# Masks in four 64-wide tiles and query sums in four 32-token column groups, in a hybrid attention and convolution layer on eight cores

## The chip, the cores and the metric

The kernel runs on all 8 cores of one Trainium2 chip. Each core takes 128 of the 1024 prompt frames and one of the 8 decode streams of 16 tokens, and no core talks to another. The metric is the device time of one launch in microseconds, which is that of the slowest core. TensorE (PE, its weight loads PEld), VectorE (DVE), ScalarE (ACT), GpSimd (POOL) and SyncE (SP, which issues the DMAs) run beside each other and meet at semaphores.

## The reference, cut to what matters

```
xn = rmsnorm(x)
h, gb, gc, q, k, v, g_conv, g_attn = split(xn @ w_in)
q = rmsnorm(q per head, q_norm_w);  k = rmsnorm(k per head, k_norm_w)
y_conv = gb * causal_conv3(gc * h)
s = q k^T / 8;  s = where(valid, s, -1e30)      # frame t of chunk c sees chunks c-2, c-1, c (64 frames each)
y_attn = softmax([s, sink]) without the sink @ v
x = x + (sigmoid(g_conv) * y_conv + sigmoid(g_attn) * y_attn) @ w_out
x = x + (silu(rmsnorm(x) @ w_gate) * (rmsnorm(x) @ w_up)) @ w_down
```

Two pieces matter here. The norm of q needs, for each token and each of 16 heads, the sum of 64 squares. And `valid` is a mask over 256 keys (128 before the core's frames, and its own 128) that depends only on which of the two 64-frame chunks a row is in. For decode tokens nothing is masked.

## The kernel before, in words

The weights come as a stream of units of 1 MB, `n` from 0 to `UNITS - 1`, issued by SP in order into five slots of `raw` (line 276). Units 0, 1, 3 and 4 give q, unit 2 (`U_K`) gives k, unit 5 (`U_V`) gives v. Units 6 to 25 are the convolution branch and both gates; after them come the output projection (from `U_OUT`) and the feed-forward layer, whose matmuls are lines 448 to 456. From unit 6 on ACT (line 686) and DVE (line 878) split each unit into a high and a low part, and PE multiplies with both (lines 401 and 403; one unit is 16 such pairs over two output tiles, 32 instructions on each engine row). ACT copies a part of each result out (line 709) and DVE adds the rest (line 942), which frees the PSUM banks for the unit after next (`bank_read`).

The order of the work is written out by hand. Each engine's program walks over the units, and `between(half)` puts the attention's steps between half units: after unit 5 come the sums of squares of q (`query_sums`), and from the end of unit 6 on, every three units, one of six attention steps `z`: `score(z)`, then two units later `transposes(z)`, then `values(z)`. Steps 0, 1, 3 and 4 are prompt heads, four at a time; steps 2 and 5 are the decode tokens and have no mask.

`v_unit` ends with the decode tokens' values (line 359), 64 passes whose 16 weight columns lie in four column groups of 32. `query_sums` comes right behind it. It has 8 matmuls (line 544). Each loads one tile's 128 tokens of squares (`q_sq`, 128x128) as the weights and streams 2 columns of `blockones`, which gives two heads' sums with tokens on partitions. Then 4 matmuls do the decode tokens (line 547). A float32 matmul is two passes in the trace, so there are 16 and 8 loads. ACT takes the root (lines 801, 802), DVE the reciprocal `q_rms` (line 1101), and unit 6 follows on PE without waiting for them.

`score(z)` first writes the mask into two PSUM banks with one matmul each (line 564): weights `chunk` (2 rows x 128 columns, bf16: which chunk a row is in), stream `mask` (2 rows x 512 columns, bf16). Then 8 matmuls of 64x64 with 192 columns (line 572, 16 passes in all, over `j`, `s` and `r`) add the scores onto it. `s` is the half of the partitions that holds a head, and `r` the chunk of 64 frames.

The constants come so: SP loads `mask_f` and `chunk_f` (lines 284, 285) behind unit 4, and DVE casts them to `mask` and `chunk` (lines 1151, 1152) in the turn of unit 5. PE's first `score` waits for semaphores `masks` and `cache_in`. POOL sets up constants at the start and then does the copies of the decode queries (lines 328, 330) when the last q is there.

Of the kernel before, what the change touches and what calls it, by code (L numbers as in the profile page):

```python
# [24 lines left out]
P = 128  # L25
D, SEQ, DEC_T = 1024, 1024, 16
KT = D // P
HD, NKV, GROUP = 64, 4, 4
# [122 lines left out]
def build(nc, io):  # L151
    ctx = ExitStack()
    with ctx:
        def sb(name, shape, dt=F32):
            return ctx.enter_context(nc.sbuf_tensor(name, shape, dt))

        def sem(name):
            return ctx.enter_context(nc.semaphore(name))
# [28 lines left out]
        spare = sb("spare", [P, 4])  # L187
        ones, blockones, ident = sb("ones", [P, P]), sb("blockones", [P, P]), sb("ident", [P, P])
        half_conv = sb("half_conv", [P, CONV_W * KT])
        mask_f, mask = sb("mask_f", [2, 2 * P]), sb("mask", [2, 2, 2 * P], BF16)  # L190
        chunk_f, chunk = sb("chunk_f", [2, P]), sb("chunk", [2, P], BF16)
        keys, keys_s = sb("keys", [P, 2, 2 * P]), sb("keys_s", [P, 2, P + DEC_T])
        q, q_s, q_s_sq = sb("q", [P, KT, MC]), sb("q_s", [P, 2, GROUP * DEC_T]), sb("q_s_sq", [P, 2, GROUP * DEC_T])
        x_col, q_bias, q_rms = sb("x_col", [P, 3]), sb("q_bias", [P, 3]), sb("q_rms", [P, NH + 2])
# [16 lines left out]
        small_in, cache_in = sem("small_in"), sem("cache_in")  # L211
        w_in = [sem(f"w_in{i}") for i in range(RAW)]
        first_in = [sem(f"first_in{h}") for h in range(QUARTERS)]
        consts, masks, xw_ready, x_tm_in = sem("consts"), sem("masks"), sem("xw_ready"), sem("x_tm_in")
        halo_ready = sem("halo_ready")
        w_hi, w_lo = sem("w_hi"), sem("w_lo")
# [40 lines left out]
        @block.sync  # L257
        def _(sp):

            for h in range(HALVES):  # L260
                ks = slice(HK * h, HK * (h + 1))
                sp.dma_start(x[:, ks, :], io["x"][:, ks, :]).then_inc(x_in[h], 16)
                if h == 0:
                    sp.dma_start(small[:, :], io["small"]).then_inc(small_in, 16)
                for r in range(2 * h, 2 * h + 2):
                    cols = slice(r * UW // QUARTERS, (r + 1) * UW // QUARTERS)
                    sp.dma_start(raw[:, 0, cols], io["first"][r]).then_inc(first_in[r], 16)
            for n in range(1, UNITS):
                if n >= RAW:

                    old = n - RAW
                    if old < U_SPLIT or old >= U_OUT:
                        sp.wait_ge(unit_done, old + 1)
                    else:
                        sp.wait_ge(w_lo, old - U_SPLIT + 1)
                sp.dma_start(raw[:, n % RAW, :], io["w"][n - 1]).then_inc(w_in[n % RAW], 16)
                if n == 1:
                    sp.dma_start(x_halo[:, :, :], io["x_halo"]).then_inc(halo_in, 16)
                if n == U_MIX + 4:
                    sp.dma_start(x_tm[:, :], io["x_tm"]).then_inc(x_tm_in, 16)  # L280
                if n == 4:
                    sp.dma_start(keys_s[:, :, 0:P], io["cache_k"]).then_inc(cache_in, 16)
                    sp.dma_start(cache_v[:, :], io["cache_v"]).then_inc(cache_in, 16)
                    sp.dma_start(mask_f[:, :], io["mask"]).then_inc(cache_in, 16)
                    sp.dma_start(chunk_f[:, :], io["chunk"]).then_inc(cache_in, 16)

            sp.wait_ge(k_ready, 3)
            sp.dma_start(io["k_own"], keys[:, :, P:2 * P]).then_inc(stored, 16)
            sp.dma_start(io["k_new"], keys_s[:, :, P:P + DEC_T]).then_inc(stored, 16)
            sp.wait_ge(v_copied, 3)  # L290
            sp.dma_start(io["v_own"], v[:, 1, :]).then_inc(stored, 16)
            sp.dma_start(io["v_new"], v_s[:, :]).then_inc(stored, 16)
            sp.wait_ge(tails_done, PAIRS)
            sp.dma_start(io["tails"], tails[:, :, :]).then_inc(stored, 16)
            for h in range(2):
                sp.wait_ge(y_ready, 2 * h + 1)
                sp.dma_start(io["y"][:, RW * h:RW * (h + 1)], y[:, RW * h:RW * (h + 1)]).then_inc(stored, 16)
                sp.wait_ge(y_ready, 2 * h + 2)
                cols = slice(D + P * h, D + P * (h + 1))
                sp.dma_start(io["y"][:, cols], y[:, cols]).then_inc(stored, 16)  # L300
            sp.wait_ge(stored, 16 * (5 + 4))

        @block.gpsimd
        def _(gp):
# [15 lines left out]
            for j in range(2, GROUPS):  # L320
# [2 lines left out]
            gp.wait_ge(group_ready, GROUPS - 1)  # L323
            gp.tensor_copy(same_token[:, :].rearrange("p (j c) -> p j c", c=32),
                           token_sum[:, :].unsqueeze(1).broadcast_to([P, GROUPS, 32])).then_inc(group_ready, 1)

            gp.wait_ge(heads_sq, 1 + PAIRS)
            gp.tensor_copy(q_s_sq[:, :, :].rearrange("p a (t c) -> p (a t) c", c=DEC_T), q_sq[:, :, 0:DEC_T]).then_inc(q_s_ready, 1)
# [10 lines left out]
        def _(pe):  # L339
# [198 lines left out]
            def query_sums():  # L538

                pe.wait_ge(heads_sq, 1 + PAIRS)  # L540
                pe.wait_ge(q_s_ready, 2)
                for t in range(KT):
                    at = 4 * (t // 2) + t % 2
                    pe.matmul(banks[:, 6, at:at + 3:2], q_sq[:, t, OWN0:MC], blockones[:, 0:HD + 1:HD], start=True, stop=True)
                for z in range(2):
                    for s in range(2):
                        mm = pe.matmul(banks[HD * s:HD * (s + 1), 6, NH + z:NH + z + 1], q_s_sq[:, z],
                                       blockones[:, HD * s:HD * s + 1], start=True, stop=True)
                mm.then_inc(heads_sum, 1)

            def score(z):
                a, jj = attention_unit(z)
                if z:

                    pe.wait_ge(probs_ready, z)
                else:
                    pe.wait_ge(v_copied, 3)
                    pe.wait_ge(masks, 3)
                    pe.wait_ge(cache_in, 64)
                pe.wait_ge(k_ready, 3)  # L560
                if jj is not None:
                    pe.wait_ge(bank_read, BANK_READS[QUERIES[2 * a + jj]])
                    for s in range(2):
                        pe.matmul(banks[:, 4 + s, :], chunk[:, :], mask[:, :, :].rearrange("r h k -> r (h k)"), start=True,  # L564
                                  stop=False, skip_group_check=True)

                    for j in range(2):
                        for s in range(2):
# [305 lines left out]
        def _(dve):  # L874
# [268 lines left out]
            for n in range(U_OUT):  # L1143
                for m in split_at(n, SLOTS - 2):
                    split_lo(m)
                if U_MIX < n < U_OUT and kind_of(n - 1) in ("gc", "ga"):
                    apply_gate(n - 1)
                between(2 * n)
                if n == U_V:
                    dve.wait_ge(cache_in, 64)  # L1150
                    dve.tensor_copy(mask[:, :, :], mask_f[:, :].unsqueeze(1).broadcast_to([2, 2, 2 * P])).then_inc(masks, 1)
                    dve.tensor_copy(chunk[:, :], chunk_f[:, :]).then_inc(masks, 1)
                read(n)
                if n == U_K:
                    normalize()
                if n == U_K + 1:
                    dve.wait_ge(xn_hi, 1)
                    dve.tensor_tensor(xn_parts[:, :, 1, :], x_sq[:, :, 0:MC], xn_parts[:, :, 0, :].bitcast(F32), ALU.subtract)\
                        .then_inc(xn_lo, 1)
                between(2 * n + 1)  # L1160
# [144 lines left out]
```

## Time and profile before

| what | us |
|---|---|
| median of 3 runs | 298.09 (296.90 to 299.69) |
| the profiled execution's own time | 298.69 |
| its span, slowest core (core 3) | 296.9 |
| what lies around the span | 1.8 |
| spans of the eight cores | 291.8 to 296.9 |
| PE busy on core 3 | 286.6 (97%) |
| DVE, ACT busy on core 3 | 203.8, 165.2 |

The span is from a core's first to its last instruction. "Granted clock" is the share of TensorE's full 2.4 GHz that the chip lets through: it is either 1.0, or 0.5 (1.2 GHz). A stretch that holds both shows a value between them. PE and PEld are two rows of the same engine: loads of the next weights overlap the matmuls that run.

### The profile page before, as it was taken

The numbers are of one execution on the slowest core, as the hardware profiler recorded it, in microseconds if no ns is written. First come the engines' busy times: TensorE is split into PE (matmuls) and PEld (weight loads), VectorE is DVE, ScalarE is ACT, GpSimd is POOL, SyncE is SP. The second block draws the span as 40 slices with busy tenths as digits, with TensorE's granted clock in tenths as the row PEclk, the third lists the DMA queues.
The fourth block names the chain that finished last, engine by engine and source line by source line (L and its number), as shares of the span: only waits on it lengthen the run. The fifth ranks groups of instructions, "written<-read, shape, count | busy, mean of one in ns | idle before, by whom it ended". The sixth has DMA issues, their size and how long they took to land.

```text
span 296.9 us, 6335 instructions; the slowest of 8 cores (291.8 to 296.9 us)
## 1 busy us (share of the span) xinstructions
PE 286.6 (97%) x2764; PEld 247.9 (83%) x2764; DVE 203.8 (69%) x259; ACT 165.2 (56%) x222; POOL 6.8 (2%) x24
## 2 busy tenths in 40 slices
PE   3799999999999999999999999999999999999995
PEld 2798989898989898989977888888888888777773
DVE  1362397489898888898997947676675675845631
ACT  2030657194949286948876956564565665454500
POOL 3000010000000000001200000000000000000000
PEclk9999997899999999999999999999999999999999
DMA  6999755996666746467257778787878875777701
GB/s 148 328 323 355 265 191 173 298 325 209 221 228 222 260 141 251 176 215 268 87 160 280 265 254 285 237 289 234 289 265 288 278 277 168 268 278 277 242 3 44
DMA packets 12115, 69.52 MB, mean 234 GB/s; under 512 B 1828, under 2 KB 2872, under 8 KB 4152
## 3 DMA queue, kind: packets, MB, share of 16 engines
q1 hardware_dynamic: 12088, 69.11, 68.6%
q8 instruction: 22, 0.36, 0.5%
q14 instruction: 5, 0.04, 0.0%
HBM read 68.14 MB, written 0.97 MB: 233 GB/s over the span
## 4 chain that ended last, share of the span: by engine, by line
PE 95%; DMA 3%; SPq 1%; DVE 0%; issue 0%; DVEq 0%
PE banks L401 20%; PE banks L448 13%; PE banks L456 12%; PE banks L449 11%; PE banks L450 11%; PE banks L403 8%; PE banks L393 4%; DMA raw<-in_first 3%; PE banks L381 3%; PE banks L354 2%; PE banks L370 1%; PE banks L607 1%; PE banks L593 1%; PE banks L572 1%; PE banks L434 1%; PE banks L564 1%
## 5 line engine op out<-in xcount | busy, mean ns | idle before, releaser
L878 DVE TENSOR_TENSOR w_parts<-raw,w_parts 128x2048 fp32r<-128x2048 f32 x57 | 130.5, 2297 | 14.0 <-ACT w_parts L686 13.8
L686 ACT ACTIVATE w_parts<-raw 128x2048 fp32r<-128x2048 f32 x57 | 109.3, 1918 | 48.6 <-DMA raw<-in_w 48.6
L401 PE MATMUL banks<-xn_parts,w_parts 128*128 128x292 f32 x320 | 84.0, 352 | 0.0
L403 PE MATMUL banks<-xn_parts,w_parts 128*128 128x146 f32 x320 | 75.3, 235 | 0.0
L401 PEld LDWEIGHTS banks<-xn_parts,w_parts 128*128 128x128 f32 x320 | 62.3, 195 | 2.0 <-issue 1.4
L403 PEld LDWEIGHTS banks<-xn_parts,w_parts 128*128 128x128 f32 x320 | 63.3, 198 | 0.0
L448 PE MATMUL banks<-w_parts,x_parts 128*128 128x512 f32 x88 | 36.2, 411 | 0.0
L449 PE MATMUL banks<-w_parts,x_parts 128*128 128x512 f32 x88 | 34.4, 391 | 0.0
L450 PE MATMUL banks<-w_parts,x_parts 128*128 128x512 f32 x88 | 34.3, 390 | 0.0
L456 PEld LDWEIGHTS banks<-raw,x_s 128*32 128x32 f32 x704 | 20.3, 110 | 3.9 <-issue 3.9
L456 PE MATMUL banks<-raw,x_s 128*32 128x128 f32 x704 | 23.2, 274 | 0.0
L448 PEld LDWEIGHTS banks<-w_parts,x_parts 128*128 128x128 f32 x88 | 16.5, 188 | 5.1 <-issue 2.2
L450 PEld LDWEIGHTS banks<-w_parts,x_parts 128*128 128x128 f32 x88 | 16.5, 188 | 3.7
L449 PEld LDWEIGHTS banks<-w_parts,x_parts 128*128 128x128 f32 x88 | 16.6, 188 | 2.8
L448 PE MATMUL banks<-w_parts,hid_parts 128*128 128x512 f32 x44 | 18.0, 410 | 0.0
L449 PE MATMUL banks<-w_parts,hid_parts 128*128 128x512 f32 x44 | 17.4, 395 | 0.0
L450 PE MATMUL banks<-w_parts,hid_parts 128*128 128x512 f32 x44 | 17.4, 395 | 0.0
L370 PE MATMUL banks<-xw,raw 128*128 128x146 f32 x32 | 8.9, 465 | 6.8 <-DMA raw<-in_first 6.8
L812 ACT ACTIVATE probs<-banks,soft,q_rms 128x256 f32<-128x256 f32 x16 | 8.8, 562 | 11.1 <-DVE soft L1130 11.1
L370 PEld LDWEIGHTS banks<-xw,raw 128*128 128x128 f32 x32 | 7.8, 332 | 7.5 <-DMA raw<-in_first 7.5
L1025 DVE SCALAR_TENSOR_TENSOR hid<-banks,rms,silu 128x512 f32<-128x512 f32 (+1 forms) x6 | 4.2, 706 | 13.8 <-ACT silu L770 13.8
L393 PEld LDWEIGHTS banks<-xw,raw 128*128 128x128 f32 x96 | 13.1, 200 | 0.2
(172 smaller groups left out, 316.5 us busy)
## 6 DMA issues: line engine op xcount, KB each, us to landing
raw<-in_w SPq DMA_DIRECT2D x62, 1024.0 KB, 5.6
raw<-in_first SPq DMA_DIRECT2D x4, 256.0 KB, 6.9
x_tm<-in_x_tm SPq DMA_DIRECT2D x1, 640.0 KB, 9.5
x<-in_x SPq DMA_DIRECT2D x2, 292.0 KB, 5.8
x_halo<-in_x_halo SPq DMA_DIRECT2D x1, 512.0 KB, 11.7
out_y<-y SPq DMA_DIRECT2D x2, 256.0 KB, 2.7
keys_s<-in_cache_k SPq DMA_DIRECT2D x1, 128.0 KB
cache_v<-in_cache_v SPq DMA_DIRECT2D x1, 128.0 KB
```

Source lines behind the costliest of these rows:

```text
L370: mm = pe.matmul(pair(0)[:, t, 0:MC], block_of(0, 2 * k + t), xw[:, k, S0:], start=(k == 0), stop=(k == KT - 1))
L381: mm = pe.matmul(pair(U_K)[:, t, 0:XC], block_of(U_K, 2 * k + t), xw[:, k, :], start=(k == 0), stop=(k == KT - 1))
L393: mm = pe.matmul(pair(n)[:, t, 0:MC], block_of(n, KT * t + k), xw[:, k, S0:], start=(k == 0), stop=(k == KT - 1))
L401: pe.matmul(out[:, 0:2 * width], block_of(n, i, 0), parts[:, k, :, :].rearrange("p e c -> p (e c)"), start=first, stop=last, skip_group_ch ...
L403: return pe.matmul(out[:, 0:width], block_of(n, i, 1), parts[:, k, 0, :], start=False, stop=last, skip_group_check=True)
L448: pe.matmul(banks[:, bank, :], high, w_parts[:, m, 0, cols], start=first, stop=last, skip_group_check=True)
L449: pe.matmul(banks[:, bank, :], high, w_parts[:, m, 1, cols], start=False, stop=last, skip_group_check=True)
L450: return pe.matmul(banks[:, bank, :], low, w_parts[:, m, 0, cols], start=False, stop=last, skip_group_check=True)
L456: mm = pe.matmul(banks[32 * j:32 * (j + 1), bank, c0:c0 + P], tokens, raw[:, n % RAW, at:at + P], start=first, stop=last, skip_group_check ...
L686: act.activation(w_parts[:, m % SLOTS, 0, :], raw[:, n % RAW, :], ACT.Copy).then_inc(w_hi, 1)
L812: act.activation(probs[:, h, :], scores[:, h, :], ACT.Exp, bias=soft[:, 1, h:h + 1], scale=q_rms[:, 8 * a + 4 * jj + h:8 * a + 4 * jj + h ...
L878: dve.tensor_tensor(w_parts[:, m % SLOTS, 1, :], raw[:, n % RAW, :], w_parts[:, m % SLOTS, 0, :].bitcast(F32), ALU.subtract).then_inc(w_lo, 1)
```

## The change

The mask's and the chunk's two rows are loaded twice, to partitions 0 and 1 and to partitions 64 and 65, of tiles that now have 128 partitions. POOL fills both bf16 tiles with zeros at the end of its constants (new semaphore `zeroed`), and DVE casts the four small pieces into them. In `score(z)` the mask of each bank is added by two matmuls of 64 rows x 64 columns in place of one of 2 rows x 128 columns: four of 512 columns for each `z`. In `query_sums` the 128 tokens of each tile go in four matmuls of 32 tokens, each in its own column group: 32 matmuls in place of 8, each still with 2 streamed columns.

```diff
-        mask_f, mask = sb("mask_f", [2, 2 * P]), sb("mask", [2, 2, 2 * P], BF16)
-        chunk_f, chunk = sb("chunk_f", [2, P]), sb("chunk", [2, P], BF16)
+        mask_f, mask = sb("mask_f", [P, 2 * P]), sb("mask", [P, 2, 2 * P], BF16)
+        chunk_f, chunk = sb("chunk_f", [P, P]), sb("chunk", [P, P], BF16)
...
-                    sp.dma_start(mask_f[:, :], io["mask"]).then_inc(cache_in, 16)
-                    sp.dma_start(chunk_f[:, :], io["chunk"]).then_inc(cache_in, 16)
+                    for s in range(2):
+                        sp.dma_start(mask_f[HD * s:HD * s + 2, :], io["mask"]).then_inc(cache_in, 16)
+                        sp.dma_start(chunk_f[HD * s:HD * s + 2, :], io["chunk"]).then_inc(cache_in, 16)
...
+            gp.memset(mask[:, :, :], 0.0).then_inc(zeroed, 1)
+            gp.memset(chunk[:, :], 0.0).then_inc(zeroed, 1)
...
-                    pe.matmul(banks[:, 6, at:at + 3:2], q_sq[:, t, OWN0:MC], blockones[:, 0:HD + 1:HD], start=True, stop=True)
+                    for g in range(4):
+                        tokens = slice(OWN0 + 32 * g, OWN0 + 32 * (g + 1))
+                        pe.matmul(banks[32 * g:32 * (g + 1), 6, at:at + 3:2], q_sq[:, t, tokens], blockones[:, 0:HD + 1:HD],
+                                  start=True, stop=True)
...
-                    pe.wait_ge(masks, 3)
-                    pe.wait_ge(cache_in, 64)
+                    pe.wait_ge(masks, 5)
+                    pe.wait_ge(cache_in, 96)
...
-                        pe.matmul(banks[:, 4 + s, :], chunk[:, :], mask[:, :, :].rearrange("r h k -> r (h k)"), start=True,
-                                  stop=False, skip_group_check=True)
+                        half = slice(HD * s, HD * (s + 1))
+                        for r in range(2):
+                            rows = slice(HD * r, HD * (r + 1))
+                            pe.matmul(banks[rows, 4 + s, :], chunk[half, rows], mask[half, :, :].rearrange("r h k -> r (h k)"),
+                                      start=True, stop=False, skip_group_check=True)
...
-                    dve.wait_ge(cache_in, 64)
-                    dve.tensor_copy(mask[:, :, :], mask_f[:, :].unsqueeze(1).broadcast_to([2, 2, 2 * P])).then_inc(masks, 1)
-                    dve.tensor_copy(chunk[:, :], chunk_f[:, :]).then_inc(masks, 1)
+                    dve.wait_ge(cache_in, 96)
+                    dve.wait_ge(zeroed, 2)
+                    for s in range(2):
+                        rows = slice(HD * s, HD * s + 2)
+                        dve.tensor_copy(mask[rows, :, :], mask_f[rows, :].unsqueeze(1).broadcast_to([2, 2, 2 * P])).then_inc(masks, 1)
+                        dve.tensor_copy(chunk[rows, :], chunk_f[rows, :]).then_inc(masks, 1)
```

## Rows read from the trace of the kernel before

**Rows 1.** The cores: span, mean granted TensorE clock

```profile
core 0: 291.8 us, clock 1.000
core 1: 294.7 us, clock 0.993
...
core 3: 296.9 us, clock 0.988
core 4: 293.3 us, clock 0.998
```

**Rows 2.** The page's chain that ended last, by engine

```profile
PE 95%; DMA 3%; SPq 1%; DVE 0%; issue 0%; DVEq 0%
```

**Rows 3.** Timeline, core 3, PEld: start us, us, what, how many

```profile
44.57 0.91 PEld L359 LDWEIGHTS banks<-raw,xw 128*16 128x16 f32 x64 [0.33 <-issue]
...
45.59 1.86 PEld L544 LDWEIGHTS banks<-blockones,q_sq 128*128 128x128 f32 x16
...
47.46 0.37 PEld L547 LDWEIGHTS banks<-blockones,q_s_sq 128*64 128x64 f32 x8
...
48.26 0.33 PEld L401 LDWEIGHTS banks<-xn_parts,w_parts 128*128 128x128 f32 x1
...
48.72 0.33 PEld L401 LDWEIGHTS banks<-xn_parts,w_parts 128*128 128x128 f32 x1
```

**Rows 4.** Timeline, core 0, PEld, the same stretch up to the first mask

```profile
43.62 1.86 PEld L544 LDWEIGHTS banks<-blockones,q_sq 128*128 128x128 f32 x16
45.49 0.31 PEld L547 LDWEIGHTS banks<-blockones,q_s_sq 128*64 128x64 f32 x8
...
49.92 0.11 PEld L564 LDWEIGHTS banks<-mask,chunk 2*128 2x128 bf16 x2
```

**Rows 5.** Windows of 4 us, core 3: PEclk is the granted clock

```profile
core 3: us, PE busy (x) PEld busy (x) DVE busy (x) ACT busy (x) POOL busy (x), PEclk, DMA share, GB/s
...
47.00:51.00 4.00, 4.00 (x27) 3.97 (x26) 3.23 (x5) 3.68 (x8) 0.00 (x0) 0.58 0.70 255
```

**Rows 6.** Timeline, core 3, the first score step

```profile
54.98 0.11 PEld L564 LDWEIGHTS banks<-mask,chunk 2*128 2x128 bf16 x2
54.99 0.60 PE L564 MATMUL banks<-mask,chunk 2*128 2x512 bf16 x2
...
55.52 0.53 PEld L572 LDWEIGHTS banks<-keys,q 64*64 64x64 f32 x16 [0.42 <-issue]
...
56.33 0.19 PEld L401 LDWEIGHTS banks<-xn_parts,w_parts 128*128 128x128 f32 x1 [0.28 <-issue]
...
56.57 0.19 PEld L401 LDWEIGHTS banks<-xn_parts,w_parts 128*128 128x128 f32 x1
```

**Rows 7.** Timelines of ACT, DVE and PEld, core 3, unit 15 to unit 18

```profile
98.01 0.41 ACT L709 ACTIVATE part<-banks 128x292 f32<-128x292 f32 x1 [0.88 <-PE banks L403]
...
101.38 1.22 DVE L1111 TENSOR_REDUCE soft<-banks 128x4 f32<-128x1024 f32 x1
...
107.86 0.46 DVE L942 TENSOR_TENSOR whole<-banks,part 128x292 f32<-128x292 f32 x1 [0.58 <-ACT part L709]
...
108.49 0.19 PEld L401 LDWEIGHTS banks<-xn_parts,w_parts 128*128 128x128 f32 x1
```

**Rows 8.** Timeline, core 3, DVE: casts of the mask and the reciprocal behind them

```profile
47.14 0.41 DVE L1151 CAST mask<-mask_f 2x512 bf16<-2x512 f32 x1
...
48.42 0.27 DVE L1101 RECIPROCAL q_rms<-q_root 128x18 f32<-128x18 f32 x1 [0.73 <-ACT q_root L802]
```

**Rows 9.** Timelines of SP and POOL, core 3, the start

```profile
9.72 0.29 SPq L285 DMA_DIRECT2D chunk_f<-in_chunk  x1
15.71 30.34 SPq L276 DMA_DIRECT2D raw<-in_w  x6
...
0.78 0.20 POOL L306 MEMSET ones<- 128x128 f32 x1
...
39.19 0.99 POOL L328 COPY q_s_sq<-q_sq 128x128 f32<-128x128 f32 x1 [35.60 <-ACT q_sq L719]
```

More of the change, by code:

```diff
@@ L213, in build @@
         first_in = [sem(f"first_in{h}") for h in range(QUARTERS)]
+        zeroed = sem("zeroed")
         consts, masks, xw_ready, x_tm_in = sem("consts"), sem("masks"), sem("xw_ready"), sem("x_tm_in")
```

## The prediction

> **What bounds the kernel now.** I read the cores first: the spans go from 291.8 to 296.9 us, the slowest core has the lowest granted clock, and core 0 with clock 1.000 is the fastest [rows 1]. Then the chain that ended last: 95% of it is PE [rows 2], so microseconds of PE's own queue are the currency, as long as no other engine is just behind. Then PE's timeline around the two places that the diff touches.
>
> The query sums are a hole in PE's work. On core 3 the sums of squares run from 45.59 to 47.46 us [rows 3]: 16 passes, one every 0.11 us or so ((1.86 - 0.19) / 15), each of which loads 128 columns of weights to stream two. The decode sums behind them take 0.4 us more, so for 2.26 us (45.59 to 47.85, where unit 6 starts) the array streams next to nothing.
>
> On core 3 unit 6 then runs at half clock. One pair of lines 401 and 403 takes 0.46 us (48.26 to 48.72) [rows 3], against 0.24 us later (56.33 to 56.57) [rows 6], and the granted clock from 47 to 51 us is 0.58, a mix of 2.4 and 1.2 GHz [rows 5]. From the first query-sum load to the first mask's load is 54.98 - 45.59 = 9.39 us on core 3 [rows 3, 6] and 49.92 - 43.62 = 6.30 us on core 0, where the clock never fell [rows 4]. So the fall costs core 3 3.09 us. Core 1, at 0.993 [rows 1], fell for about half as long. From there to the end both cores take the same time: 296.9 - 55.0 = 241.9 us and 291.8 - 49.9 = 241.9 us [rows 1, 4, 6]. The spread of the cores is thus their start and this one fall. Core 3 without it would span 293.8 us, and core 4, which had none, spans 293.3.
>
> **The query sums.** The change makes 64 passes of 32 weight columns out of 16 passes of 128. What a pass costs depends on whether passes in different column groups overlap. Line 359 is this very form: 64 loads in four column groups in 0.91 us [rows 3], 0.013 us a pass, though each has 64 columns to stream. Line 547 loads 64 columns in two halves: 8 in 0.31 us [rows 4], about 0.03 us a pass for twice the width and half the groups, so a quarter of that, 0.007, would be the best for the new form. Bounds: 64 x 0.007 = 0.45 us and 64 x 0.013 = 0.83 us from these rows; 64 x 0.111 / 4 = 1.8 us if only the width counts and nothing overlaps; 64 x 0.111 = 7.1 us if neither does. I take 0.6 us, between the first two, since line 359 shares the groups and is held by its 64 streamed columns. From the last load of a group of line 359 to line 544 there is now a step of about 0.2 us, which 128-wide passes need and passes of the same column form should not; I count 0.15 of it as gained. The step before line 547 stays. Before: 1.87 us; after: 0.6 + 0.2 = 0.8 us; with the first step, the gain is 1.2 us, on every core.
>
> One sentence of the Trainium skill speaks against this. The page "TensorE: Matmul & The Clock Gate" (section "Wait — 56ns, not 53.3ns?") says that the starts of two matmuls are never closer than about 25 ns, however few columns they stream. By that, 64 passes take 1.6 us and the gain is 0.2 us. The trace does not agree: line 359 has a pass every 0.013 us [rows 3].
>
> **The clock.** With the gain, the stretch that streams next to nothing shrinks from 2.26 to about 1.2 us (0.8 and 0.4). In this execution the clock fell on three of eight cores, always right around the end of this stretch, and nowhere else until the end, although scores and transposes also leave gaps (0.42 and 0.28 us around one score step [rows 6]). So I expect the shorter stretch to leave the clock up. That is 3.1 us on the slowest core, and it is the largest and least certain term: if the fall comes for another reason, it is 0; if only part of the executions lose it, the median gains 1.5 (one shorter fall, as on core 1).
>
> **The masks.** Four of the six score steps have one. Now two passes of 512 columns go one after the other, and the loads of line 572 come 0.54 us after the first mask load, 0.42 of it idle on PEld [rows 6]: the 64x64 passes wait until the 2x128 ones are through. Afterwards masks and scores have one form. The 16 score passes of 192 columns need 0.81 us (55.52 to 56.33), 0.05 each, while lines 401 and 403 stream 292 + 146 columns in 0.24 us, so 192 columns alone would take 0.1 us or more [rows 6]: the four quarters of the array do run side by side. Then four mask passes cost one stream, half of 0.54, 0.27 us, and the first score loads slip under it. Bounds: 0.27 us saved and 0.42 us (all of the idle time); if the four passes ran one by one they would take 1.08 us, a loss of 0.54. I take 0.30 us saved per step.
>
> What is late next? At the step before unit 18 (`z` = 3) DVE and ACT are just behind. ACT takes the part of unit 15 when PE is done with it (98.01); the chain over DVE's conv, reduction and softmax (101.38), ACT's exponentials and the next part ends with line 942 at 107.86 + 0.46 = 108.32, and PE starts unit 18, which needs that bank, at 108.49 [rows 7]. The mask of `z` = 3 lies beside this chain, not in it, so of its 0.30 only about 0.1 stays. After `z` = 0, 1 and 4 the same lead is more than a microsecond, and chains start again from PE. Sum: 3 x 0.30 + 0.1 = 1.0 us.
>
> **What comes free.** DVE casts four pieces instead of two: 0.6 us more from 47.14, so it is done at 48.3 us, when its next instruction waits for ACT until 48.42 anyway [rows 8]. If that cover were gone it would cost DVE 0.6 us, and PE needs DVE's result only at the first score, 6 us later. SP issues two more small DMAs, at some 0.3 to 0.4 us each, behind 9.72; its next one waits for PE until 15.71 [rows 9]. POOL's fills have the size of a few of line 306 (0.2 us) and lie ahead of a wait of 35.6 us [rows 9]. The new wait for `zeroed` stands in DVE's queue ahead of unit 5's work, over 40 us after the fills. All of these I take as 0; the worst is the 0.6.
>
> **The sum.** Profiled execution: 298.69, span 296.9 (1.8 around it). 296.9 - 3.1 (clock) - 1.2 (query sums) - 1.0 (masks) = 291.6 on core 3, and core 4 comes to 293.3 - 2.2 = 291.1, so core 3 stays the slowest. Plus 1.8: **293.4 us**. The median of before, 298.09, is 0.6 below the profiled run; its three runs spread over 2.8 us, which is about the size of a fall (1.6 or 3.1), so I don't shift the forecast by the 0.6: with no falls the runs should lie closer together.
>
> **The rivals.** (1) The clock falls all the same, because what lets it fall is the whole change from wide to small passes (line 359 included) and not these 16 loads. For it: it fell on three cores and not on five with the same stretch, so there is something in it that I don't see. Against it: half of the stretch is gone. Time: 298.69 - 2.2 = 296.5 us. (2) Passes have a floor (the page's 25 ns), or overlap only in their width: 1.6 to 1.8 us for the sums and the clock as before. 298.69 - 1.0 - 0.2 = 297.5 us. Against it: line 359. (3) The four mask passes run one by one, since two write the same bank: 4 x 0.54 = 2.2 us lost instead of 1.0 gained; 293.4 + 3.2 = 296.6 us. Against it: the score passes do the same to the same banks and overlap. (4) The other side, slower: a pass with two streamed columns costs its fixed price whatever its width and group, 0.111 us as in rows 3, so 64 take 7.1 us in place of 1.8, and the hole in PE's work grows to 7.5 us on every core. 298.69 + 5.3 - 1.0 = 303.0 us with the clock down at least as long as now. It decides from 0.045 us a pass ((1.87 + 1.0) / 64) upward. Against it: 0.013 and 0.03 us a pass in the two forms nearest to it.
>
> **How the numbers follow.** Forecast 0.74, rival 1 0.10, rival 2 0.06, rival 3 0.06, rival 4 0.04. A measurement of this kernel can tell about 1% from no change, 3 us, so "faster" ends at 295.1. The forecast, with its terms at their bounds (sums 0.9 to 1.4, masks 0.8 to 1.5, clock 1.6 to 3.1, start of the cores 1 us either way), goes from 291.6 to 295.7 us and is almost always faster by over 1%; rivals 1 to 3 lie within 1%, some of rival 1 beyond it. Faster 0.76, within 1% 0.20, slower 0.04. The range takes the forecast's own and rivals 1 and 3: 291.6 to 296.8.
>
> **What would show each step.** Line 544 in 64 loads within 0.45 to 0.85 us; clock 1.000 from start to end on all eight cores, unit 6's pairs at 0.24 us throughout; lines 564 to 401 at a score step in about 1.05 us instead of 1.35, with four mask passes starting almost at once; a wait of PE for line 942 ahead of unit 18. Wrong would be: a clock under 0.99 on some core behind the query sums, line 544 over 1.6 us, or mask passes 0.2 us apart.

## The result, and the profile after

The changed kernel takes 293.01 us (median of 4 runs, 292.25 to 293.61), against 297.5 us for the kernel before beside it (4 runs, 295.76 to 299.69): a ratio of 0.9862 [0.9831, 0.9893]. The forecast was 293.4 us. In many executions of the experiments, in the kernel before as in the others, some cores ran at a granted clock of 0.81 (a third value beside the 1.0 and 0.5 of the trace before) for about half of the span; what follows uses the cores that had none of this, called undisturbed, and the time of a launch only where all eight cores were (in `e3`, `e5`, `e9` and `e10` none was).

First the cores of the profiled execution after (292.88 us), as in [rows 1].

```profile
core 3: 290.6 us, clock 0.998
core 4: 289.5 us, clock 0.998
core 5: 290.2 us, clock 1.000
core 6: 291.1 us, clock 1.000
core 7: 291.1 us, clock 0.998
```

No core is under 0.998; what is missing from 1.000 is the clock's fall at the very end of the span, which [rows 1] hold as well (core 4). Before, the spans lay 5.1 us apart; now they lie 1.6 us apart. The chain that ended last is still PE, so PE's time is still the currency:

```profile
PE 92%; DMA 4%; DVE 1%; SPq 1%; issue 0%; DVEq 0%
```

**The query sums.** PEld's timeline on core 7, to be held against [rows 3] and [rows 4]:

```profile
43.90 0.91 PEld L364 LDWEIGHTS banks<-raw,xw 128*16 128x16 f32 x64 [0.33 <-issue]
44.75 0.71 PEld L551 LDWEIGHTS banks<-blockones,q_sq 128*32 128x32 f32 x64
45.48 0.31 PEld L555 LDWEIGHTS banks<-blockones,q_s_sq 128*64 128x64 f32 x8
45.81 0.19 PEld L406 LDWEIGHTS banks<-xn_parts,w_parts 128*128 128x128 f32 x1
...
46.05 0.19 PEld L406 LDWEIGHTS banks<-xn_parts,w_parts 128*128 128x128 f32 x1
```

Four times as many loads take 0.73 us to the first decode load, in place of 1.87, and L551 starts before L364's busy time has ended; before, a step lay between the two. Behind the sums unit 6's pairs come every 0.24 us (45.81 to 46.05) and the windows show the full clock, where [rows 5] had 0.58:

```profile
core 7: us, PE busy (x) PEld busy (x) DVE busy (x) ACT busy (x) POOL busy (x), PEclk, DMA share, GB/s
...
45.00:47.00 2.00, 2.00 (x77) 1.97 (x67) 2.00 (x2) 1.91 (x6) 0.00 (x0) 1.00 0.44 78
47.00:51.00 4.00, 4.00 (x46) 3.51 (x44) 3.50 (x6) 3.94 (x7) 0.00 (x0) 1.00 0.94 299
```

**A score step.** The same view, core 7, the first score step, against [rows 6]:

```profile
49.90 0.11 PEld L575 LDWEIGHTS banks<-mask,chunk 64*64 64x64 bf16 x4
49.93 0.68 PEld L583 LDWEIGHTS banks<-keys,q 64*64 64x64 f32 x16
50.89 0.19 PEld L406 LDWEIGHTS banks<-xn_parts,w_parts 128*128 128x128 f32 x1 [0.28 <-DVE w_parts L889]
```

The four mask passes run beside each other: PE is done with them in less time than with the two of [rows 6] (0.60 us).

```profile
49.91 0.41 PE L575 MATMUL banks<-mask,chunk 64*64 64x512 bf16 x4
```

The scores' loads start 0.03 us behind the masks' in place of 0.54, and from the first mask load to unit 7 it is 0.99 us in place of 1.35. The 0.42 us of idle time is gone. The 0.28 ahead of unit 7 is as before, whatever releaser stands there: the split that unit 7 needs had ended at 46.92.

**Ahead of unit 18.** DVE and PEld on core 6, whose first mask load is at 50.00, against [rows 7]:

```profile
102.22 0.46 DVE L953 TENSOR_TENSOR whole<-banks,part 128x292 f32<-128x292 f32 x1 [0.58 <-ACT part L720]
```

```profile
101.69 0.85 PEld L604 LDWEIGHTS banks<-ident,probs 128*128 128x128 f32 x8
102.80 0.19 PEld L406 LDWEIGHTS banks<-xn_parts,w_parts 128*128 128x128 f32 x1 [0.25 <-issue]
```

Here is the wait that the prediction named: PEld is idle for 0.25 us and starts unit 18 0.12 us after line 953 has freed the bank (102.68). The page says "issue" for it; that it is this bank is what `e5_old_mask_z3` and `e7_conv_later` test.

**The casts.** DVE's timeline on core 7, against [rows 8]:

```profile
47.42 0.42 DVE L1165 CAST mask<-mask_f 2x512 bf16<-2x512 f32 x1
47.76 0.21 DVE L1166 CAST chunk<-chunk_f 2x128 bf16<-2x128 f32 x1
48.00 0.27 DVE L1112 RECIPROCAL q_rms<-q_root 128x18 f32<-128x18 f32 x1
48.31 2.29 DVE L889 TENSOR_TENSOR w_parts<-raw,w_parts 128x2048 fp32r<-128x2048 f32 x1
```

The reciprocal no longer waits for ACT: the cover that the prediction named went with the earlier sums. The 0.6 us stays free for another reason: the split behind it (line 889) ends at 50.60 and is unit 8's, which PE starts at 54.83.

**Stages.** The timelines of PEld give the same stage times on every core whose clock was whole, within 0.05 us. Q is the first query-sum load, M the first mask load, both by their start; the units by the start of their first pair.

| us | Q to M | M to unit 7 | M to unit 18 | unit 18 to 25 |
|---|---|---|---|---|
| before, clock whole (5 cores) | 6.30 | 1.34 | 53.51 | 33.38 |
| before, core 3 | 9.40 | 1.34 | 53.51 | 33.38 |
| after, all 8 cores | 5.15 | 0.99 | 52.81 | 33.02 |

From core 3 before (span 296.9) to core 7 after (291.1): 9.40 - 5.15 = 4.25 us up to the masks, of which 3.10 is the clock (9.40 - 6.30) and 1.15 the sums, and 0.17 more for the step ahead of them; 0.70 and 0.36 in the two stretches with masks; the start of the core 0.67 earlier, the end 0.36 later. Together 5.79, against 5.8 in the spans.

### The profile page after: what moved, and what is told of

Same layout as the page of the kernel before. It is cut to its first block, busy times and chain, and to the rows that moved or that the text cites. A ratio compares the mean times of both kernels' runs of the same rounds, so it can differ in the third digit from the quotient of the medians.

```text
span 291.1 us, 6454 instructions; the slowest of 8 cores (289.5 to 291.1 us)
## 1 busy us (share of the span) xinstructions
PE 278.3 (96%) x2820; PEld 240.8 (83%) x2820; DVE 204.2 (70%) x261; ACT 164.5 (56%) x222; POOL 7.4 (3%) x26
## 4 chain that ended last, share of the span: by engine, by line
PE 92%; DMA 4%; DVE 1%; SPq 1%; issue 0%; DVEq 0%
PE banks L406 20%; PE banks L453 13%; PE banks L461 13%; PE banks L454 12%; PE banks L455 12%; PE banks L408 8%; DMA x_halo<-in_x_halo 4%; PE banks L398 3%; PE banks L386 3%; PE banks L359 2%; PE banks L618 1%; PE banks L604 1%; PE banks L583 1%; PE banks L439 1%; SPq L268 1%; DVE xw L916 1%
## 5 line engine op out<-in xcount | busy, mean ns | idle before, releaser
L406 PE MATMUL banks<-xn_parts,w_parts 128*128 128x292 f32 x320 | 80.9, 343 | 0.0
L408 PE MATMUL banks<-xn_parts,w_parts 128*128 128x146 f32 x320 | 74.0, 231 | 0.0
L406 PEld LDWEIGHTS banks<-xn_parts,w_parts 128*128 128x128 f32 x320 | 60.2, 188 | 2.3 <-issue 1.8
L408 PEld LDWEIGHTS banks<-xn_parts,w_parts 128*128 128x128 f32 x320 | 61.2, 191 | 0.0
L453 PEld LDWEIGHTS banks<-w_parts,x_parts 128*128 128x128 f32 x88 | 16.5, 188 | 5.1 <-issue 2.2
L455 PEld LDWEIGHTS banks<-w_parts,x_parts 128*128 128x128 f32 x88 | 16.5, 188 | 3.7
L398 PE MATMUL banks<-xw,raw 128*128 128x146 f32 x96 | 12.5, 288 | 1.0 <-DMA raw<-in_w 1.0
L398 PEld LDWEIGHTS banks<-xw,raw 128*128 128x128 f32 x96 | 12.2, 189 | 1.4 <-DMA raw<-in_w 1.2
L375 PE MATMUL banks<-xw,raw 128*128 128x146 f32 x32 | 6.0, 364 | 6.7 <-DMA raw<-in_first 6.7
```

Source lines behind the costliest of these rows:

```text
L375: mm = pe.matmul(pair(0)[:, t, 0:MC], block_of(0, 2 * k + t), xw[:, k, S0:], start=(k == 0), stop=(k == KT - 1))
L398: mm = pe.matmul(pair(n)[:, t, 0:MC], block_of(n, KT * t + k), xw[:, k, S0:], start=(k == 0), stop=(k == KT - 1))
L406: pe.matmul(out[:, 0:2 * width], block_of(n, i, 0), parts[:, k, :, :].rearrange("p e c -> p (e c)"), start=first, stop=last, skip_group_ch ...
L408: return pe.matmul(out[:, 0:width], block_of(n, i, 1), parts[:, k, 0, :], start=False, stop=last, skip_group_check=True)
L453: pe.matmul(banks[:, bank, :], high, w_parts[:, m, 0, cols], start=first, stop=last, skip_group_check=True)
L455: return pe.matmul(banks[:, bank, :], low, w_parts[:, m, 0, cols], start=False, stop=last, skip_group_check=True)
```

## The experiments

The theory: three gains of PE's own time, which add up. The sums are short because loads into different column groups run side by side; the clock stays up because of that; a mask step saves 0.35 us except where a chain over DVE and ACT is next. The rivals: the fall of the clock has nothing to do with these sums, or has to do with their form and not their length; the mask's gain comes from one thing alone; the missing gain at `z` = 3 lies elsewhere.

**Each half of the change alone.** `e1_sums_only` is the kernel before with the new loop of `query_sums`:

```diff
-                    pe.matmul(banks[:, 6, at:at + 3:2], q_sq[:, t, OWN0:MC], blockones[:, 0:HD + 1:HD], start=True, stop=True)
+                    for g in range(4):
+                        tokens = slice(OWN0 + 32 * g, OWN0 + 32 * (g + 1))
+                        pe.matmul(banks[32 * g:32 * (g + 1), 6, at:at + 3:2], q_sq[:, t, tokens], blockones[:, 0:HD + 1:HD],
+                                  start=True, stop=True)
```

> Only the query sums are changed; the masks are as before. Theory (the sums carry the clock): the 64 loads of the sums take 0.6 to 0.7 us, first query-sum load to first mask load is 5.15 us on every core, no core under clock 0.997, masks cost 1.06 us more than in the changed kernel: about 294.1 us, ratio 0.988. Rival (the whole change is needed to keep the clock up, or the faster masks are what moved the time): some core at 0.988 to 0.995 in most executions and 295.5 us or more.

`e2_masks_only` is the kernel before with all the rest of the diff and its old query sums:

```diff
+                        half = slice(HD * s, HD * (s + 1))
+                        for r in range(2):
+                            rows = slice(HD * r, HD * (r + 1))
+                            pe.matmul(banks[rows, 4 + s, :], chunk[half, rows], mask[half, :, :].rearrange("r h k -> r (h k)"),
+                                      start=True, stop=False, skip_group_check=True)
```

> Only the masks are changed; the query sums are as before. Theory: 1.06 us less than before and the falls of the clock as before (some core at 0.995 or less in most executions, 7.8 or 9.3 us from the first query-sum load to the first mask load on it, 6.3 on the others): about 296.4 us, ratio 0.996. Rival (the masks carry the clock too): every core at 0.998 or more and about 294.3 us. Score step from first mask load to the next unit's first load: 0.99 us, as in the changed kernel.

Sums alone: 295.36 and 295.17 us, Q to M 5.15 us on all eight cores, the later stages as before. The stages are as expected; the time is 1.1 to 1.3 us above the expected 294.1, and core 6, the slowest of the profiled execution, had started late: its first query-sum load is at 46.12, that of the others at 44.15 to 45.71. Masks alone: 296.97 and 297.76 us (expected 296.4), the later stages as after (52.77 and 33.02), and Q to M 6.29 us on core 6, 7.87 on six cores, 9.42 on core 7. The cores of masks alone:

```profile
core 3: 295.2 us, clock 0.988
core 4: 293.1 us, clock 0.994
core 5: 295.0 us, clock 0.988
core 6: 291.4 us, clock 1.000
core 7: 295.2 us, clock 0.988
```

Seven of eight cores lost the clock with the old sums, none behind the new ones; so the fall goes with the sums, and in the stages the two halves add up without touching each other. A fall can also come elsewhere: core 6 of sums alone shows 0.993, but its fall is at 16.5 us, long before the sums, and cores 3 and 5 of masks alone have one at 16 us beside the one behind the sums.

**What about the sums lets the clock fall?** The two theories: how long the stretch with two streamed columns is, or that something else changes there. `e3_sums_thrice` does the 32 narrow matmuls three times over (the same values again), `e4_wide_56` keeps the 8 wide matmuls of the kernel before and streams 56 columns instead of 2 (each sum comes out 28 times, ACT reads one of each, and the decode sums move behind them in the bank; the diff below leaves that out):

```diff
-                for t in range(KT):
+                for t in [t for _ in range(3) for t in range(KT)]:
```

> The changed kernel, with the column-group sums issued three times over (the same values written three times), so that the stretch in which the array streams next to nothing is about as long as before, 2.2 to 2.5 us, but in narrow passes. Theory A (the length of that stretch lets the clock fall): 1.3 us more work and the falls are back on some cores, 295.5 to 297 us, some core at 0.995 or less. Theory B (the wide passes with two columns let it fall, narrow ones in column groups keep it up): 294.3 us and every core at 0.998 or more.

```diff
-                    pe.matmul(banks[:, 6, at:at + 3:2], q_sq[:, t, OWN0:MC], blockones[:, 0:HD + 1:HD], start=True, stop=True)
+                    pe.matmul(banks[:, 6, 56 * t:56 * (t + 1)], q_sq[:, t, OWN0:MC], blockones[:, 36:92], start=True, stop=True)
...
```

> The kernel before, with the same 8 wide matmuls for the query sums, but each streams 56 columns in place of 2 (the sums come out 28 times over, ACT reads one of each). A pass is held by its load, so the sums should still take 1.8 us and the stretch is as long as before. Theory A (the stretch's length, or what is loaded, decides): falls as before, about 297.5 us. Theory C (what is streamed decides): no falls, every core at 0.998 or more, about 295.3 us (the changed kernel's 293.0 plus 1.15 for the sums and 1.06 for the masks), ratio 0.993.

`e3` did not answer the question. Its clock fell on every undisturbed core, but not for the sums alone (PEld, core 7):

```profile
44.76 1.78 PEld L551 LDWEIGHTS banks<-blockones,q_sq 128*32 128x32 f32 x192
46.56 0.31 PEld L555 LDWEIGHTS banks<-blockones,q_s_sq 128*64 128x64 f32 x8
...
47.13 0.19 PEld L406 LDWEIGHTS banks<-xn_parts,w_parts 128*128 128x128 f32 x1
51.00 0.28 PEld L408 LDWEIGHTS banks<-xn_parts,w_parts 128*128 128x128 f32 x1 [3.68 <-issue]
```

PE stood still for 3.68 us three instructions into unit 6 (3.68 to 6.33 us on the six undisturbed cores), waiting for nothing that the profile shows. The DMA view of core 7 from 47.5 to 51 us (packets, MB, share of 16 engines) has one packet on the queue that carries instructions; from 42.5 to 47.5 us there is none:

```profile
q8 instruction: 1, 0.02, 2.5%
```

On core 7 the clock falls at 48.25, within the standstill. The long sums or the standstill can have dropped it, so nothing is told apart. `e4` had, on the four undisturbed cores of its profiled execution, Q to M 6.35 us and no fall there. On core 2, a disturbed one, the clock did fall from 0.81 to 0.50 at 52.9 us, 3.2 us behind its first query-sum load: with 56 columns the fall is not ruled out on a core that is slowed already. The one launch of `e4` that was undisturbed took 297.55 us, against 295.3 expected; two of its cores show 0.992 and 0.993, and no trace tells where they fell. So the question was put in other ways. `e8_group_major` and its repeat change only the order of the narrow matmuls, so that 16 passes in a row go into one group:

```diff
-                for t in range(KT):
-                    at = 4 * (t // 2) + t % 2
-                    for g in range(4):
-                        tokens = slice(OWN0 + 32 * g, OWN0 + 32 * (g + 1))
+                for g in range(4):
+                    tokens = slice(OWN0 + 32 * g, OWN0 + 32 * (g + 1))
+                    for t in range(KT):
+                        at = 4 * (t // 2) + t % 2
```

> The changed kernel with the same 32 matmuls of the query sums in another order: all eight tiles of column group 0, then of group 1, and so on, so that neighbours in PE's queue share a column group. Theory (the gain is that loads into different groups run side by side): 64 loads take about 64 x 0.028 = 1.8 us, as long as before. Rival (the narrow load itself is cheap, or PE reorders far enough to mix the groups): 0.6 to 0.9 us.

> The changed kernel with the query sums ordered by column group, as e8, now in more executions. The sums take 1.74 us instead of 0.6, in the same 64 narrow passes. Theory A (the length of the stretch in which next to nothing is streamed lets the clock fall): falls on some cores in most executions, as in the kernel before; 7.8 us from the first query-sum load to the first mask load where it fell, 6.3 where not; 1.1 to 3 us over the changed kernel. Theory B (wide passes do it): every core at 0.998 or more, 294.1 us.

The repeat, core 5, PEld:

```profile
45.07 1.83 PEld L551 LDWEIGHTS banks<-blockones,q_sq 128*32 128x32 f32 x64
46.92 0.31 PEld L555 LDWEIGHTS banks<-blockones,q_s_sq 128*64 128x64 f32 x8
47.25 0.19 PEld L406 LDWEIGHTS banks<-xn_parts,w_parts 128*128 128x128 f32 x1
...
48.20 0.33 PEld L406 LDWEIGHTS banks<-xn_parts,w_parts 128*128 128x128 f32 x1
...
48.66 0.33 PEld L406 LDWEIGHTS banks<-xn_parts,w_parts 128*128 128x128 f32 x1
```

The same 64 loads, in the other order, take 1.83 us instead of 0.71: in one group they go one after the other, 1.83 / 64 = 29 ns for each, and the side-by-side loading is what the change gains. And with the old length the old fall is back: six of eight cores of this execution fell right behind the sums (Q to M 7.84 us, against 6.27 on the two that did not), in launches of 294.95 to 297.31 us, a ratio of 0.9926 [0.9831, 1.0021] to before. (`e8` had one such core of eight, and 294.15 us.) So it is not the wide passes, nor the change from wide to narrow ones.

`e10_sums_twice` doubles the narrow passes and keeps their order; `e12_wide_56_again` repeats `e4`.

```diff
-                for t in range(KT):
+                for t in [t for _ in range(2) for t in range(KT)]:
```

> The changed kernel with the column-group sums issued twice (three times had PE stand still for 3.7 us in unit 6, with nothing shown to wait for, and a fetch of 16 KB by the instruction queue under way). Theory (PE had eaten its instructions faster than they were fetched): 128 passes instead of 192 leave a shorter stop, under 2 us, or none; 0.6 us for the added passes. Rival (the stop belongs to something else in the stretch): 3.7 us again.

> The kernel before with 56 streamed columns in each of the 8 wide matmuls, as e4, now in more executions. Theory A (length alone): falls on about half of the cores, as before, ratio 1.00. Theory C (it matters what is streamed in it, and not how long the stretch is): no falls behind the query sums, 6.35 us from the first query-sum load to the first mask load on every undisturbed core; ratio 0.993.

`e10`: 128 loads in 1.25 us, Q to M 5.68 us and no fall behind the sums on its two undisturbed cores; core 6 has a short standstill later, in unit 7 (see the last section). 64 passes more cost 5.68 - 5.15 = 0.53 us, 8.3 ns each. `e12` (296.38 us), core 2:

```profile
46.32 1.86 PEld L543 LDWEIGHTS banks<-blockones,q_sq 128*128 128x128 f32 x16
48.24 0.31 PEld L546 LDWEIGHTS banks<-blockones,q_s_sq 128*64 128x64 f32 x8
48.57 0.19 PEld L401 LDWEIGHTS banks<-xn_parts,w_parts 128*128 128x128 f32 x1
...
48.81 0.19 PEld L401 LDWEIGHTS banks<-xn_parts,w_parts 128*128 128x128 f32 x1
```

The stretch is as long as before, 1.86 us, with the same loads; only more is streamed, and unit 6 keeps its full pace on all eight cores. A trace tells where the clock fell, and there is one trace for each run. The other executions have only a mean clock for each core. The table gives both: the undisturbed cores whose clock fell to 0.5 behind the sums in the traces, and those with a mean clock of 0.9965 or less, wherever they fell, in all executions (one fall of 3.41 us at half clock makes 0.994). The kernel before fell at different rates on the three chips of the experiments, A (`e1` to `e4`), B (`e7` and `e10` to `e12`) and C (`e5`, `e6`, `e8`, `e9`), so a mean is to be held against the kernel before on the same chip.

| kernel | fell behind the sums, in the traces | mean clock of 0.9965 or less, all executions |
|---|---|---|
| before (1.86 us, 2 columns) | 3 of 8 | A 18 of 38, B 66 of 110, C 1 of 8 |
| masks only (old sums) | 7 of 8 | A 19 of 34 |
| group by group (1.83 us, 2 columns) | 7 of 16 | B 39 of 76, C 1 of 8 |
| after (0.71 us, 2 columns) | 0 of 8 | 1 of 32 |
| sums only | 0 of 8 | A 1 of 24 |
| `e5`, `e6`, `e7`, `e9` (the short sums too) | 0 of 24 | B 3 of 34, C 1 of 40 |
| sums twice (1.25 us, 2 columns) | 0 of 2 | B 0 of 6 |
| wide passes, 56 columns (1.86 us) | 0 of 12 | A 4 of 18, B 0 of 24 |
| sums three times, with the standstill | 6 of 6 | A 30 of 30 |

Of the 4 of 18, two are cores whose loss lies near the end of the span (0.81 from 277 us on); the other two are those of 297.55 us. On undisturbed cores what counts is how long PE streams next to nothing: both the shortened stretch and one of the old length that streams more keep the clock. That is the prediction's reason, against its rival 1. How long the stretch may be is not shown; between 1.25 us of sums, with two traced cores, and 1.83 us there is no run.

**The masks.** `e9_mask_64x128` adds each bank's mask with one matmul of 64 rows and 128 columns, so that the two of them use different rows of the array, but not yet the form of the scores:

```diff
-                        for r in range(2):
-                            rows = slice(HD * r, HD * (r + 1))
-                            pe.matmul(banks[rows, 4 + s, :], chunk[half, rows], mask[half, :, :].rearrange("r h k -> r (h k)"),
-                                      start=True, stop=False, skip_group_check=True)
+                        pe.matmul(banks[:, 4 + s, :], chunk[half, :], mask[half, :, :].rearrange("r h k -> r (h k)"),
+                                  start=True, stop=False, skip_group_check=True)
```

> The changed kernel with each bank's mask added by one matmul of 64 rows x 128 columns (two for each score step, in different row halves). Theory (two things gain: side-by-side streams, and one form for masks and scores): the two streams overlap, so the scores' first load comes 0.3 us after the first mask load with a change of form between, score step from first mask load to the next unit 1.10 to 1.15 us. Rival (the form has to be 64x64 for any overlap): 1.34 us, as before. Rival (only the overlap counts): 0.99 us, as in the changed kernel.

PEld, core 4:

```profile
49.62 0.10 PEld L573 LDWEIGHTS banks<-mask,chunk 64*128 64x128 bf16 x2
49.94 0.53 PEld L581 LDWEIGHTS banks<-keys,q 64*64 64x64 f32 x16 [0.23 <-issue]
50.75 0.19 PEld L406 LDWEIGHTS banks<-xn_parts,w_parts 128*128 128x128 f32 x1 [0.28 <-issue]
```

M to unit 7 is 1.13 us, between 1.34 and 0.99. The two streams of 512 columns now run beside each other, which saves 0.21; the scores' loads still wait 0.23 us, and passes of the scores' own form save 0.14 more. The Trainium skill's page "TensorEngine Tiling (Array Packing)", section "Key Properties", says that a change of the tiling mode drains TensorE. This step agrees, at 0.14 us, but no run here tells a drain from another cost of the change of form.

**Where z = 3's gain went.** The theory is the chain over ACT and DVE to line 953. `e5_old_mask_z3` gives that step its old mask form back, `e6_old_mask_z4` the next masked step:

```diff
+                        if z == 3:
+                            pe.matmul(banks[:, 4 + s, :], chunk[0:2, :], mask[0:2, :, :].rearrange("r h k -> r (h k)"),
+                                      start=True, stop=False, skip_group_check=True)
+                            continue
```

> The changed kernel with the old mask form (one matmul of 2 rows x 128 columns for each bank) at score step z = 3 alone. Theory (this step's gain is taken back by PE's wait for the bank of unit 16 ahead of unit 18): first mask load to unit 18 stays at 52.8 us, as in the changed kernel, and PE's wait ahead of unit 18 goes. Rival (each of the four masks gains its 0.35 us to the end): 53.15 us.

> The changed kernel with the old mask form at score step z = 4 alone. Theory (z = 4 lies beside nothing and gains in full): unit 18 to unit 25 takes 33.38 us as in the kernel before, against 33.02 in the changed one. Rival (some of it is absorbed there as well): under 33.3 us.

With the old form at `z` = 3, core 3 of `e5`:

```profile
44.87 0.71 PEld L551 LDWEIGHTS banks<-blockones,q_sq 128*32 128x32 f32 x64
...
102.00 0.86 PEld L608 LDWEIGHTS banks<-ident,probs 128*128 128x128 f32 x8
102.83 0.19 PEld L406 LDWEIGHTS banks<-xn_parts,w_parts 128*128 128x128 f32 x1
```

Unit 18 starts 57.96 us after the first query-sum load, and so it does after (102.80 - 44.84). The transposes come 0.28 us later (57.13 against 56.85 us behind that load) and the wait of 0.25 us is gone. The mask of `z` = 3 gives nothing to the end. With the old form at `z` = 4 (core 0) the time comes back in full: unit 18 to 25 takes 136.66 - 103.29 = 33.37 us, as before, against 33.02.

```profile
103.29 0.19 PEld L406 LDWEIGHTS banks<-xn_parts,w_parts 128*128 128x128 f32 x1 [0.25 <-issue]
```

```profile
136.66 0.19 PEld L406 LDWEIGHTS banks<-xn_parts,w_parts 128*128 128x128 f32 x1
```

`e7_conv_later` takes work out of that chain: one `conv_pair` is done by DVE behind the softmax's first half and no longer ahead of it.

```diff
-                    conv_pair(i)
+                    if n != U_MIX + 9:
+                        conv_pair(i)
...
+                if n == U_MIX + 9:
+                    conv_pair(2)
```

> The changed kernel, with DVE's depthwise convolution of unit 15 moved behind the first softmax step of z = 3 (same work, other order on DVE). Theory (the chain part of unit 15, convolution, reduction, exponentials, part of unit 16 sets unit 18's start, and the convolution of 1.8 us can leave it): PE's wait ahead of unit 18 goes, first mask load to unit 18 falls from 52.81 to 52.46 us, the rest of the span is unchanged: about 0.35 us less than the changed kernel, 292.7 us, ratio to before 0.985. Rival (PE then waits for something else just behind, such as probs of z = 3 or DVE's low part of unit 18): less than 0.2 us.

DVE and PEld, core 1, whose first mask load is at 49.82:

```profile
93.79 1.22 DVE L1123 TENSOR_REDUCE soft<-banks 128x4 f32<-128x1024 f32 x1
...
95.51 0.49 DVE L945 TENSOR_SCALAR conv<-u,half_conv 128x146 f32<-128x146 f32 x2
...
101.04 0.45 DVE L953 TENSOR_TENSOR whole<-banks,part 128x292 f32<-128x292 f32 x1
```

```profile
102.28 0.19 PEld L406 LDWEIGHTS banks<-xn_parts,w_parts 128*128 128x128 f32 x1
```

Line 953 is done at 101.49, 0.79 us ahead of unit 18, PE waits for nothing, and M to unit 18 is 102.28 - 49.82 = 52.46 us, 0.35 less than after: the whole gain of `z` = 3. The stage shows it on each undisturbed core. The time does not (293.56 and 294.01 us, expected 292.7): the ratio is 0.9839 [0.9753, 0.9924] against 0.9862 [0.9831, 0.9893] to before. It is too small a step to be told from the start of the cores, and so this version is not called faster than the change.

## Why the prediction was right, and where it was off

- **What bounds it, and what lies beside PE.** PE in both profiles. SP's, POOL's and DVE's additions cost nothing, but the reason for DVE's casts was half wrong: their named cover, the wait for ACT, went away with the earlier sums, and another, unit 8's slack of 4.2 us, took its place.
- **The query sums.** Predicted 0.8 us in place of 1.87 and 0.15 of the step ahead; measured 0.73 and 0.17. So 1.32 us instead of 1.2. The pass rate was 0.6 us / 63 = 9.5 ns, between the two nearest rows, as chosen. Rivals 2 and 4 fall: rival 2 put the sums at 1.6 to 1.8 us, which is what they take with one group at a time (1.83) but not with the groups in turn (0.71), and rival 4 put a pass at 111 ns, where even one group at a time took 29. By the Trainium skill's page "TensorE: Matmul & The Clock Gate", section "Wait — 56ns, not 53.3ns?", with its 25 ns between starts, 64 passes would by an estimate take 1.6 us. The trace has 0.6 us with the groups in turn, so the rule does not bind across column groups; with one group at a time it comes close to what was measured.
- **The clock.** Predicted 3.1 us on the slowest core, for the reason that the stretch with next to nothing streamed gets shorter. Measured 3.10 (9.40 against 6.30), and on undisturbed cores the experiments bear out the reason: the fall is there with the old sums and with narrow ones of the old length, and not with short ones or with 56 columns. That the term was 3.1 and not 1.6 is the chance of the profiled execution, in which core 3 fell for 6.83 us; of the 17 falls behind these sums in the traces (before, masks only, group by group), 15 lasted 3.41 us. What stays open is why only a part of the cores fall with the same stretch, and why the fall begins anywhere from 2.1 to 4.0 us behind the first query-sum load, at times well into unit 6; no run here settles it.
- **The masks.** The mechanism was right and the size a little low: 0.35 us per step, not 0.30. The other term that was mis-sized is `z` = 3: of it nothing stays, not 0.1, since the chain was already level with PE in the kernel before: there unit 18 started 0.17 us behind line 942's end [rows 7], and where it waits, after, it is 0.12. By luck the two errors nearly cancel: three steps of 0.35 give 1.06 us, against 1.0 predicted.
- **The sum.** 291.6 us was predicted for the span of core 3, and 291.1 is the slowest span after. Of the difference, 0.12 is the sums, 0.06 the masks, and the rest the start and the end of the cores (0.67 less, 0.36 more), which no step of the change sets. That core 3 would stay the slowest did not come true: it started 1.0 us earlier and spans 290.6 us, and cores 6 and 7 are the slowest. So close a hit of the total, 0.5 us where single cores' starts moved by up to 1 us, is partly luck.
- **The median.** It fell by 4.5 us, of which 2.4 are PE's own (1.32 and 1.06); the rest, about 2.1, fits what the falls cost the slowest core (1.6 us for one, 3.1 for two), but it holds the scatter of the starts too, and no run takes the two apart. The prediction's 3.1 holds for a core with a fall of 6.8 us at half clock, and the two that fell once lost half of it.

## What to carry to other kernels

When several small matmuls follow each other with few streamed columns, put their weight columns in different column groups and alternate between them: here 64 such passes took 0.71 us, against 1.83 us group by group. Look behind every stretch in which PE streams next to nothing, for the granted clock: the stretch itself cost 1.9 us and the half-speed matmuls behind it up to 3.1 more, on the core that sets the time. Before a shortened step is counted in full, look for the next bank or tile that PE needs from another engine; `z` = 3 and `z` = 4 have the same edit, and only one of them paid.

## What the runs showed that was not expected

- PE can stand still behind many short passes, and the likely cause is that its instructions run out. With 192 narrow passes in 1.78 us it stood still for 3.68 to 6.33 us in unit 6, on all six undisturbed cores. The queue that carries instructions moved one 16 KB piece meanwhile, and PE went on 1.2 to 1.5 us after that piece had ended, on each of these cores. With 128 passes in 1.25 us one of two undisturbed cores, core 6, stood still for 0.78 us in unit 7; its piece ended at 53.14 us, again 1.35 us ahead. The other, core 7, whose piece had ended at 49.15, did not stop. That PE waited for this fetch is argued from these times; no run took it away. The restart of core 6:

```profile
54.49 0.19 PEld L406 LDWEIGHTS banks<-xn_parts,w_parts 128*128 128x128 f32 x1 [0.78 <-issue]
```

- On undisturbed cores the clock can be held by streaming more: 56 columns in place of 2 left the sums at 1.86 us and kept the clock, and Q to M was 6.35 us against 7.87 or 9.40 for the same loads when it fell. With the loads side by side it was 5.15.
